# Seven PSUM banks, another order of modulation, and the first input weights loaded one place earlier

**Trace summary.** The page is one execution under the profiler, slowest core; times in us unless marked ns, Lnnn a source line. Parts: engine busy times, 40 slices in busy tenths (PEclk is TensorE's granted clock), DMA queues, the critical chain, the costliest instruction groups (busy, mean ns, idle before and its releaser), DMA issues.

```text
span 1367.6 us, 27808 instructions
## 1 busy us (share of the span) xinstructions
PE 1073.1 (78%) x11134; PEld 691.7 (51%) x11134; DVE 502.0 (37%) x939; ACT 359.6 (26%) x764; POOL 101.7 (7%) x96
## 2 busy tenths in 40 slices
PE   2688879988896498979989158899984798989880
PEld 0466666544443254545555147796642454545440
DVE  0661313665345132223323464116824222322223
ACT  1431203555412021112111451205731111111111
POOL 2100000000100200000000223420001000000001
PEclk9899989999998699999999667999996899999995
DMA  9977566862655589998997542219006699999953
GB/s 289 294 199 209 193 260 206 316 238 95 193 210 215 209 338 336 399 367 345 389 360 280 183 109 77 63 62 327 29 3 275 260 390 381 390 384 384 388 222 104
DMA packets 89289, 340.87 MB, mean 249 GB/s; under 512 B 13722, under 2 KB 50664, under 8 KB 66662
## 3 DMA queue, kind: packets, MB, share of 16 engines
q1 hardware_dynamic: 61478, 292.98, 58.3%
q0 software_dynamic: 9568, 25.94, 6.0%
q10 hardware_dynamic: 18144, 20.47, 4.7%
HBM read 313.23 MB, written 26.13 MB: 248 GB/s over the span
## 4 chain that ended last, share of the span: by engine, by line
PE 41%; DMA 29%; DVE 12%; issue 6%; ACTq 5%; ACT 4%; POOL 1%; SPq 1%; DVEq 0%; POOLq 0%
DMA big<-hbuf 20%; PE bank L802 9%; PE bank L891 6%; PE bank L938 5%; PE bank L800 5%; ACTq L1316 4%; PE bank L880 3%; DMA ring<-in_w_mod_dram 3%; PE bank L922 3%; PE bank L773 3%; PE bank L755 3%; PE bank L841 2%; DMA h_t<-in_w_up_dram 2%; DMA ring<-in_w_up_dram 2%; PE bank L904 1%
## 5 line engine op out<-in xcount | busy, mean ns | idle before, releaser
L938 PE MATMUL bank<-ring,big 128*32 128x256 f32 x3520 | 250.4, 399 | 8.3 <-DMA h_t<-in_w_up_dram 3.2
L938 PEld LDWEIGHTS bank<-ring,big 128*32 128x32 f32 x3520 | 130.8, 115 | 87.3 <-issue 23.5
L802 PE MATMUL bank<-ring_parts,h_t_parts 128*128 128x384 f32 (+3 forms) x512 | 151.1, 375 | 29.6 <-DVE ring_parts L564 18.1
L1799 DVE COPY big<-big 32x1024 f32 (+1 forms) x78 | 85.6, 1098 | 109.2 <-issue 50.9
L802 PEld LDWEIGHTS bank<-ring_parts,h_t_parts 128*128 128x128 f32 x512 | 101.6, 207 | 43.9 <-issue 29.4
L1809 DVE TENSOR_TENSOR big<-big,bank 64x256 f32<-64x256 f32 x74 | 31.3, 423 | 243.2 <-ACT big L1305 243.2
L922 PE MATMUL bank<-ring,big 128*32 128x256 f32 x1760 | 109.9, 392 | 0.0
L1305 ACT ACT_TABLE_LOAD x37 | 47.5, 1283 | 230.4 <-issue 197.2
L904 PE MATMUL bank<-cst,big 32*128 32x32 f32 x608 | 51.8, 225 | 57.7 <-DVE big L1799 57.6
L802 PE MATMUL bank<-ring_parts 128*128 128x384 f32 (+3 forms) x256 | 95.4, 373 | 0.0
L773 PE MATMUL bank<-cst,h_tok 128*128 128x128 f32 x368 | 57.1, 301 | 46.5 <-ACT h_tok L1113 31.7
(11 more groups left out here) (212 smaller groups left out, 1346.3 us busy)
## 6 DMA issues: line engine op xcount, KB each, us to landing
ring<-in_w_mod_dram SPq DMA_DIRECT2D x24, 2048.0 KB, 9.9
ring<-in_w_gate_dram SPq DMA_DIRECT2D x24, 2048.0 KB, 18.7
ring<-in_w_up_dram SPq DMA_DIRECT2D x24, 2048.0 KB, 16.3
ring<-in_w_down_dram SPq DMA_DIRECT2D x24, 2048.0 KB, 14.1
big<-hbuf ACTq DMA_DIRECT2D x82, 128.0 KB, 11.7
hbuf<-big ACTq DMA_DIRECT2D x296, 32.0 KB, 8.1
ring<-in_w_in_dram SPq DMA_DIRECT2D x6, 1536.0 KB, 9.5
hbuf<-zeros SPq DMA_DIRECT2D x3, 2816.0 KB, 24.4
```

The source lines that it names most:

```text
L802: mm = pe.matmul(dst[:, lo:n], h[:, k, i * P:(i + 1) * P], w[:, k, lo:n], **flags)
L938: mm = pe.matmul(gu[32 * j:32 * j + 32, 0:256], hgt[:, k, :], w[:, k, 256 * (j % 2):256 * (j % 2) + 256], start=(k == 0), stop=(k == KD - ...
L1799: dve.tensor_copy(hg[0:BLOCK, :].rearrange("r (k p) -> r k p", k=KD), hg_ring[0:BLOCK, at].rearrange(by_row, k=KD)).then_inc(hg_ready[l], 1)
```

**Timings so far.**

| what | value |
|---|---|
| median of 3 runs | 1369.07 us (1368.25 to 1374.71) |
| the profiled execution | 1369.37 us, span 1367.6 us |
| TensorE matmul busy | 1073.1 us, 78% of the span |
| VectorE, ScalarE, GpSimd busy | 502.0, 359.6, 101.7 us |
| TensorE busy, 84 to 120 us | 31.18 of 36 us |
| TensorE busy, 120 to 150 us | 27.82 of 30 us |
| TensorE busy, 800 to 830 us (layer 1's F) | 19.25 of 30 us |
| F of tile 3 in layer 0 | 80.21 to 85.9 us |

**Task.**

```python
for l in range(2):
    mod = silu(c) @ w_mod[l] + b_mod[l]            # 6 x 1024, and the same from c_ctx
    sh1, sc1, g1, sh2, sc2, g2 = split(mod, 6)
    h  = rms_norm(x, norm_attn[l]) * (1 + sc1) + sh1       # hc likewise from ctx
    p  = h @ w_in[l]                               # 512 tokens x 1024 x 2560
    # p is cut into q, k, v of three groups of heads: neighbourhood, differential, GQA
    # GQA: q = rope(rms_norm(q, q_norm)), k = rope(rms_norm(k, k_norm))
    x  = x + g1 * (attention(p) @ w_out[l])
    x  = x + g2 * hier_moe(rms_norm(x, norm_ffn[l]) * (1 + sc2) + sh2)
```

**Modification.** The rotation of transposes and input products goes over seven banks instead of six. In both layers VectorE and ScalarE modulate tiles 2 and 3 one after the other, and `gqa_rows` and `squares` of tiles 0 and 1 come after them; ScalarE splits D's high part between. GpSimd makes the low parts of F (layer 0) and D (both layers). The load of F's weights (item 4 of `RING`) is issued before that of the fourth modulation piece (item 3).

```diff
-    def rotate(key):
-        order.append((key, turn[0] % 6))
+    def rotate(key, of=6):
+        order.append((key, turn[0] % of))
         turn[0] += 1
...
-                    rotate(("tr1", l, t, half))
+                    rotate(("tr1", l, t, half), 7)
...
-                rotate(("F", l, t))
+                rotate(("F", l, t), 7)
...
-                rotate(key)
+                rotate(key, 7)
...
-            for item, _ in RING[2:5]:
-                load_item(item)
+
+            for n in (2, 4, 3):
+                load_item(RING[n][0])
             sp.dma_start(x_res[:, XT:, :], io["ctx"][0]...
...
-                if l == 0:
-                    for t in range(2, TILES):
-                        stats(t)
-                        squares(t - 2)
-                        modulated(t)
-                    high_parts("D")
-                else:
-                    stats(2)
-                    modulated(2)
-                    stats(3)
-                    squares(0)
-                    high_parts("D")
-                    modulated(3)
-                    squares(1)
+                for t in range(2, TILES):
+                    stats(t)
+                    modulated(t)
+                high_parts("D")
+                squares(0)
+                squares(1)
...
                 modulated(0)
-                if l == 0:
-                    low_parts(dve, l, "F")
                 modulated(1)
...
-                if l == 0:
-                    for t in range(2, TILES):
-                        first_norm(t)
-                        gqa_rows(t - 2)
-                        modulated(t)
-                else:
-                    first_norm(2)
-                    modulated(2)
-                    first_norm(3)
-                    gqa_rows(0)
-                    modulated(3)
-                    gqa_rows(1)
-                if LOW_BY_VECTOR[l]:
-                    low_parts(dve, l, "D")
+                for t in range(2, TILES):
+                    first_norm(t)
+                    modulated(t)
+                gqa_rows(0)
+                gqa_rows(1)
                 for t in range(2, TILES):
                     gqa_rows(t)
                 if LOW_BY_VECTOR[l]:
+
+                    dve.wait_ge(w_split[l], 4)
                     low_parts(dve, l, "A")
...
                 if l == 0:
+                    low_parts(pool, l, "F")
                     pool.wait_ge(mod_done, 1)
...
-                if not LOW_BY_VECTOR[l]:
-                    for g in IN_ITEMS[1:]:
-                        low_parts(pool, l, g)
+                for g in "D" if LOW_BY_VECTOR[l] else IN_ITEMS[1:]:
+                    low_parts(pool, l, g)
```

**Forecast.** It took transfers to bound the opening and TensorE's order to set the first 90 us. 1369.1 us plus 8.5 in layer 0 minus 1 in layer 1 gave 1376.6; it predicted 1376.5 us, range 1369 to 1385.

**Effect.** Run time went up by 1.0%.

| | before | changed |
|---|---|---|
| median | 1369.07 us (1363.81 to 1376.38, 17 runs) | 1382.54 us (1376.16 to 1391.87, 17 runs) |
| ratio to before | 1 | 1.0102, 95% interval 1.008 to 1.0123 |
| the profiled execution | 1369.37 us, span 1367.6 us | 1376.69 us, span 1374.8 us |

The profiled execution of the changed kernel is one of its shortest: it is only 7.3 us longer than that of before, while the medians differ by 13.5 us. The trace therefore serves for where time is lost, and the runs for how much.

The account below looks back on a forecast made before the run.

Parts of the forecast that it names:

- The late fourth piece of modulation weights: Layer 0's opening: F's weights load ahead of the fourth piece, so it and all modulation come 5.1 us later.
- Low parts on GpSimd take about 5 us each: Layer 0, F's low parts: moved from VectorE, 2.29 us each, to GpSimd, about 5 us each.
- the forecast wait for the second half: Layer 0: F of tile 0 waits for the second half, near 65 us, and ends near 69 instead of 61.
- VectorE is free meanwhile: Layer 0: transposes of tiles 2 and 3 no longer wait for VectorE; F of tile 2 ends near 83 us.
- F of tile 3 waits for the bank of F of tile 0: Layer 0: bank emptied only after modulating tile 3, at 83.5 to 88.5 us; F of tile 3 ends 8.5 us later.
- The delay stays: After layer 0's F: TensorE works nearly without a gap and next loads wait for its products, so +8.5 us remains.
- Layer 1 gives 1 us back: Layer 1: F of tile 2 gets a free bank, F of tile 3 again waits for tile 0's pass: -1 us.
- The way to the other side: Banks and order pay some 6 us in layer 1, 3 in layer 0: about 1364 us; faster by over 0.5%: 0.09.

**Why the prediction was right, and where its steps missed.**

The change made the kernel 1.0% slower (1.008 to 1.0123), 1382.54 us at the median. The forecast was slower, 1376.5 us with a range of 1369 to 1385, so sign and range held and the centre was 6 us short. The terms held less well than the range. The forecast added 8.5 us in layer 0 and took 1 off in layer 1; in the trace F of tile 3 came 15.1 us late in layer 0, 4.5 of these were gone by the output product, and layer 1 added 2.3. So it is in part luck that the sum came near: a missing term in layer 0 was in part offset by time won back behind it.

**The main cause.** Two parts make the loss, and without both it is gone: with the load order and layer 0's low parts put back the kernel took 0.9993 of the time before (0.9965 to 1.0021). With the load order alone put back the loss fell from 1.02% to 0.43%, with the low parts alone put back on VectorE to 0.59%. GpSimd's part is not its slowness alone. While it subtracts, VectorE's casts, a small scaling and its operations with two inputs in SBUF that overlap it are held to about its end, and they stand in the chain that TensorE waits for: the pass over F of tile 0 (VectorE's `gqa_rows`, which reads the product and frees its bank) took 9.5 us instead of 5.0. Of the 6.6 us by which GpSimd's low parts delayed F of tile 3, this is some 4.5 and the slower subtraction some 2.3.

**The late fourth piece of modulation weights: right.** The forecast was 5.1 us, the load time of a piece. Against the changed kernel with the old load order the piece came 5.0 us later (46.49 against 41.50 us) and F of tile 0 started 5.7 us later (62.03 against 56.32). In two more pairs that differ in the load order alone the piece came 4.7 and 5.7 us later and F of tile 0 started 6.2 and 6.0 us later. Against the trace of before the changed kernel's columns of modulation are 6.8 us late (52.98 against 46.17). Part of that is TensorE's clock and not the load: the piece's matmuls ran 3.65 us instead of 1.92, and the granted clock from 36 to 50 us was 0.50 (1.2 GHz) instead of 0.88. With the old load order, after waits of 1.34 and 1.33 us, they still ran 3.38 and 3.64 us; of eight traces only that of before has 1.92. Put back, the load order was worth some 8 us of time. Made alone on the kernel before, the new load order moved TensorE's F products by 6.2 us but the time by only about 3 (-0.3 to +6.3): how much of it the rest of the kernel takes up is open.

**"Low parts on GpSimd take about 5 us each": right, a little less.** Two took 9.19 us. F of tile 0 started at 62.03 us with the first of them; the second was there at 66.57, before TensorE asked for it, so the forecast wait for the second half did not come. F of tile 0 ended at 70.6 us, where the forecast had 69, as its first matmuls ran at the lower clock. The Trainium skill, "GPSIMD Engine Reference", section "3.1 Elementwise — side-by-side cycle accounting", has 4497 ns for an addition of 2048 fp32 columns against 2293 on VectorE. The trace agrees for this subtraction (9.19 us for two, 2.29 each on VectorE).

**"VectorE is free meanwhile": the step that failed.** The forecast let VectorE, rid of the low parts, prepare tiles 1 to 3 and make its pass at full speed while GpSimd worked. It was held instead. The cast of a tile took 4.10 us instead of 0.43, the subtraction 5.46 instead of 1.22, a multiplication in the pass over F of tile 0 3.61 instead of 0.57, and that pass 9.5 instead of 5.0 us. The transposes of tile 2 still waited 1.69 us for VectorE, F of tile 2 ended at 85.2 rather than near 83, and F of tile 3 started at 95.29 rather than near 88.5. With the low parts back on VectorE the pass took 5.0 us and F of tile 3 started at 88.66. The Trainium skill, "SBUF — State Buffer", section "Who interferes with whom", says that a VectorE instruction with two inputs in SBUF, or in a two-port mode, contends with a GpSimd instruction that reads SBUF for one shared pair of ports, and that the later one blocks until the other is done. By that rule the trace agrees: the reduction and the multiplication with one input in PSUM kept their 0.69 us in the middle of GpSimd's work. Such rows were there before the change: in layer 1 a cast took 3.02 us (at 821.68) and an addition 3.76 (at 816.26) beside GpSimd's low parts, and they were not read as a price.

**"F of tile 3 waits for the bank of F of tile 0": right in mechanism, small alone.** The wait was 10.10 us. With the next bank taken instead it was gone, and the loss fell to 0.38% (0.12% to 0.63%). The trace has 4.1 us of this at the end of layer 0's D, lost again by 206 us to the clock, and 5.8 us in layer 1. This one edit took off as much as either of the two main parts, but it is a gain beside them and not the source of the loss: with both undone the wait was still 5.62 us and the loss nil. There the wait takes the place of 2.87 us ahead of the transposes of tile 3 and 1.59 ahead of F of tile 3, which the new order does away with; the wait ahead of the transposes of tile 2 stays (1.75 us, 1.89 before). It is where GpSimd's delay reached TensorE, not its source. Putting the old order back did not help (1.0085, 1.005 to 1.0119), because the same GpSimd work then held the modulation of tile 3.

**"The delay stays": mostly.** In the traces 10.6 of 15.1 us were left at 210 us. 2.5 us of the difference are matmuls that ran at the higher clock in one trace and the lower in the other (5.74 and 8.24 us for 24), 2.0 us are shorter gaps between the transposes after D; another 1.6 us was lost by the clock up to the end of D and won back by it in B. The medians differ by 13.5 us, near the 10.6 and layer 1's 2.3 us together.

**"Layer 1 gives 1 us back": wrong in sign, small.** Its stretch, from its first transpose to the first one after D, took 71.3 us instead of 69.0 (70.2 to 70.7 in three more kernels with the same layer 1). The wait of 6.98 us ahead of F of tile 2 went, of which some 3.1 had been a held VectorE addition and not the order; and one of 10.07 us came ahead of F of tile 3, again with GpSimd's low parts of D inside VectorE's pass (3.62 us for the multiplication). With the old order of VectorE's work the stretch took 68.9 us.

The way to the other side, free banks and an unbroken order that pay in both layers while the late piece costs less than 5 us, did not come: order and banks without the two costly parts were level with the kernel before. With one bank skipped layer 1's stretch was 65.4 us, so something of the kind was to be had there, and this change did not take it.

**What to carry to other kernels.**

Work that moves to GpSimd is paid twice if VectorE works beside it on SBUF: for each VectorE cast or operation with two SBUF inputs that meets a GpSimd instruction add the rest of that instruction's length, and ask which of them TensorE waits for. While the start is bound by loads, order them by first use: one 2 MB piece put ahead of its turn delayed the products behind it by 5.7 to 6.2 us, a little more than its load time of 5.1. Before a difference in TensorE's pace is put down to a change, look whether it is there in other executions without the change. Before a rotation of banks is lengthened, write down which product meets which one that is not yet read; a skip of one bank was worth 0.6% here.

**What the runs showed of the hardware.**

A VectorE instruction of 0.17 us (a scaling of 8 columns) took 1.60 us beside GpSimd's subtraction of 2048 columns, so small size does not spare an instruction. The kind does: beside the next such subtraction a reciprocal of 8 columns (at 88.24 us) took its usual 0.20 us. VectorE's cast, of 0.43 us, started at 58.07 us, ended at 62.17, just after the first GpSimd instruction gave way to the second (61.86).

TensorE's granted clock fell in places that differ between executions of nearly the same work. The first chunk of A took 5.7 us in the changed kernel, with the low parts back on VectorE, and with the load order put back beside them; it took 8.2 to 8.7 us before, with the load order alone put back and with the bank skipped, after the same D products and transposes with gaps of 1.3 to 1.9 us. This hides about 3 us in any comparison of two single traces at that point. The first chunk of B went with it: 5.6 to 5.7 us in the first three, 7.2 to 7.3 in the others. Why the clock falls in one and not in the other stays open.

The stretch from the output product to layer 1, which the change does not touch, took 415.3 us before (365.74 to 781.03), 409.9 in the changed kernel and 408.0 with the load order alone changed. This explains why the profiled pair differs by only 7.3 us. Over all eight traces it was 408.0 to 415.3 us and does not simply shrink with a later start (413.1 us in the latest, from 382.92): why it differs is open.
